# Mixture-of-experts step: the order in which the experts are computed is worked out on the chip from their row counts

## The edit

Among experts 1 to 31, those with more than one block (M of them) and those with one (S) get a key: 2 S (r + 1) for the r-th with several blocks, (M + 1)(2 r + 1) for the r-th with one, both counted from r = 0; expert 0 gets 0, and the expert's number breaks ties. The place of an expert is the number of keys not above its own, less one; the block table, the running block counts and the loads go by place. This is computed with a few small matmuls and VectorE operations between the counts and the tables, and the products that make the tables move into the first block, behind its first unit. One of the two products that put the sample rows into PSUM bank 4 comes earlier. The loop of the loads reads one more value for each expert, the expert's number.

```diff
--- before.py
+++ after.py
@@ -75,7 +75,7 @@
               ("expert", np.broadcast_to(i[None, :NE], (P, NE))),
               ("eps", np.full((P, 1), EPS)), ("qscale", np.full((P, 1), -0.5 * np.log(128.0))),
               ("thr", np.broadcast_to(64.0 * np.arange(1, 5)[None, :], (P, 4))),
-              ("eid", np.arange(P)[:, None] % NE)]
+              ("eid", np.arange(P)[:, None] % NE), ("later", np.arange(P)[:, None] % NE > 0)]
     at, out = 0, []
     for name, a in parts:
         CONST[name] = (at, a.shape[1])
@@ -267,7 +267,10 @@
         logitT = moe(TOK)
         posT = moe(TOK)
         gmT = moe(TOK)
-        cnt = moe(16)
+        cnt = moe(32)
+        keys = moe(NE)
+        not_after = moe(NE)
+        place = moe(NE)
         Eb = moe(SLOTS)
         Eb3 = moe(SLOTS // 2).bitcast(BF16)
         Eb3f = moe(SLOTS)
@@ -495,10 +498,11 @@
             w2 = t["moe_w2"][0].rearrange("e (u p k) n -> (e u) p k n", u=2, p=P)
             with sp.Fori(0, NE - 1) as e:
                 through = sp.value_load(tab[0:1, bass.ds(96 + e, 1)], min_val=1, max_val=MAXB)
+                expert = sp.value_load(tab[0:1, bass.ds(129 + e, 1)], min_val=1, max_val=NE - 1)
                 for u in range(6):
                     s = uslot[u]
                     sp.wait_ge(used[s], through)
-                    src = w1[bass.ds(e * 4 + 4 + u, 1)] if u < 4 else w2[bass.ds(e * 2 + 2 + u - 4, 1)]
+                    src = w1[bass.ds(expert * 4 + u, 1)] if u < 4 else w2[bass.ds(expert * 2 + u - 4, 1)]
                     sp.dma_start(unit_dst(u), src.rearrange("a p k n -> p (a k) n")).then_inc(landed[s], 16)
 
             wg = t["ple_gate_w"][0].rearrange("(k p) n -> p k n", p=P)
@@ -988,8 +992,9 @@
             for tt, (t0, tn) in enumerate(TILES):
                 m = mm(ps[0:NE, 4, 0:1], mask[0:tn, tt, :], cst("ones", tn, 1), tt == 0, tt == 2)
             m.then_inc(sem("rank_done"), 1)
-            pe.wait_ge(sem("blocks_ready"), 1)
-            mm(ps[0:NE, 4, 8:9], cst("tri", NE, NE), cnt[0:NE, 4:5], True, True).then_inc(sem("through_done"), 1)
+            pe.wait_ge(sem("order_ready"), 2)
+            mm(ps[0:NE, 4, 8:10], cst("before", NE, NE), cnt[0:NE, 10:12], True, True)
+            mm(ps[0:NE, 4, 12:14], cst("ones", NE, NE), cnt[0:NE, 10:12], True, True).then_inc(sem("rank_done"), 1)
             pe.wait_ge(sem("rank_ready"), 3)
             for tt, (t0, tn) in enumerate(TILES):
                 pe.transpose(ps[0:NE, 5, t0:t0 + tn], pos[0:tn, tt, :], ident[0:tn, 0:tn])
@@ -997,13 +1002,29 @@
             m.then_inc(sem("rankT_done"), 1)
 
             select_first()
-            pe.wait_ge(sem("E_ready"), 1)
+            def fill_samples(g):
+
+                return mm(ps[64 * g:64 * g + 64, 4, :], ident[0:64, 0:64], x[0:64, 2, 512 * g:512 * g + 512], True, True)
+
+            pe.wait_ge(sem("order_ready"), 3)
             pe.wait_ge(sem("rankT_ready"), 2)
-            for tt, (t0, tn) in enumerate(TILES):
-                mm(ps[0:tn, 7, SLOTS * tt:SLOTS * tt + SLOTS], posT[0:NE, t0:t0 + tn], Eb[0:NE, :], True, True)
-                mm(ps[0:tn, 7, 256 + SLOTS * tt:256 + SLOTS * tt + SLOTS], gmT[0:NE, t0:t0 + tn], Eb[0:NE, :], True, True)
-            mm(ps[0:1, 7, 192:256], cst("eid", NE), Eb[0:NE, :], True, True)
-            mm(ps[0:1, 7, 448:480], cnt[0:NE, 5:6], ident[0:NE, 0:NE], True, True).then_inc(sem("perblock_done"), 1)
+            mm(ps[0:NE, 7, 448:480], keys[0:NE, :], cst("ident", NE, NE), True, True).then_inc(sem("rank_done"), 1)
+            fill_samples(0)
+            pe.wait_ge(sem("order_ready"), 4)
+            mm(ps[0:NE, 7, 480:481], not_after[0:NE, :], cnt[0:NE, 4:5], True, True)
+            mm(ps[0:NE, 7, 481:482], not_after[0:NE, :], cst("ones", NE, 1), True, True).then_inc(sem("rank_done"), 1)
+
+            def tables():
+
+                pe.wait_ge(sem("E_ready"), 1)
+                pe.wait_ge(sem("rankT_ready"), 3)
+                for tt, (t0, tn) in enumerate(TILES):
+                    mm(ps[0:tn, 7, SLOTS * tt:SLOTS * tt + SLOTS], posT[0:NE, t0:t0 + tn], Eb[0:NE, :], True, True)
+                    mm(ps[0:tn, 7, 256 + SLOTS * tt:256 + SLOTS * tt + SLOTS], gmT[0:NE, t0:t0 + tn], Eb[0:NE, :], True, True)
+                mm(ps[0:1, 7, 192:256], cnt[0:NE, 14:15], Eb[0:NE, :], True, True)
+                mm(ps[0:1, 7, 448:480], cnt[0:NE, 5:6], place[0:NE, :], True, True)
+                mm(ps[0:1, 7, 480:512], cst("eid", NE), place[0:NE, :], True, True).then_inc(sem("perblock_done"), 1)
+
             def turn_rows(value):
                 pe.wait_ge(sem("xsel_ready"), value)
                 for j in range(4):
@@ -1064,6 +1085,8 @@
                             for g in range(2):
                                 c0 = 1024 * part + 512 * g
                                 m = mm(ps[64 * g:64 * g + 64, bank, :], xselT[:, k, :], w[:, kk, c0:c0 + 512], k == 0, False)
+                        if part == 0 and u == 0:
+                            tables()
                         if part:
                             m.then_inc(used[s], 1)
 
@@ -1104,9 +1127,7 @@
                         following = next_expert()
                 return following
 
-            for g in range(2):
-                m = mm(ps[64 * g:64 * g + 64, 4, :], ident[0:64, 0:64], x[0:64, 2, 512 * g:512 * g + 512], True, True)
-            m.then_inc(sem("pgT_done"), 1)
+            fill_samples(1).then_inc(sem("pgT_done"), 1)
             hidden_first()
             pe.wait_ge(sem("bias_moved"), 32)
             pe.wait_ge(sem("bias_chain"), 5)
@@ -1156,7 +1177,7 @@
                         m.then_inc(sem("hT_done"), 1)
 
             pe.wait_ge(sem("router_in"), 16 * 8)
-            pe.wait_ge(sem("rankT_ready"), 3)
+            pe.wait_ge(sem("rankT_ready"), 4)
             for tt in range(2):
                 for g in range(2):
                     q = 32 * (2 * tt + g)
@@ -1805,7 +1826,9 @@
             ch.link(dve.tensor_copy(cnt[q, 8:9], ps[q, 4, 0:1]))
             ch.link(TS(cnt[q, 0:4], cst("thr", NE), cnt[q, 8:9], None, ALU.is_lt))
             ch.link(dve.tensor_reduce(cnt[q, 9:10], cnt[q, 0:4], AX.X, ALU.add))
-            TS(cnt[q, 4:5], cnt[q, 9:10], 1.0, None, ALU.add).then_inc(sem("blocks_ready"), 1)
+            ch(TS(cnt[q, 4:5], cnt[q, 9:10], 1.0, None, ALU.add))
+            STT(cnt[q, 10:11], cnt[q, 9:10], 0.0, cst("later", NE), ALU.is_gt, ALU.mult).then_inc(sem("order_ready"), 1)
+            STT(cnt[q, 11:12], cnt[q, 9:10], 0.0, cst("later", NE), ALU.is_equal, ALU.mult).then_inc(sem("order_ready"), 1)
             for tt, (t0, tn) in enumerate(TILES):
                 R = slice(0, tn)
 
@@ -1816,34 +1839,49 @@
             for tt, (t0, tn) in enumerate(TILES):
                 m = TS(Psel1[0:tn, tt, :], cst("slot", tn, SLOTS), pos[0:tn, tt, 0:1], None, ALU.is_equal)
             m.then_inc(sem("psel_ready"), 1)
-            dve.wait_ge(sem("through_done"), 1)
-            dve.wait_ge(sem("blocks_ready"), 1)
-            ch.link(dve.tensor_copy(cnt[q, 5:6], ps[q, 4, 8:9]))
-            ch.link(TT(cnt[q, 6:7], cnt[q, 5:6], cnt[q, 4:5], ALU.subtract))
+            dve.wait_ge(sem("rank_done"), 2)
+            dve.wait_ge(sem("order_ready"), 2)
+            ch.link(dve.tensor_copy(cnt[q, 24:30], ps[q, 4, 8:14]))
+            ch(TS(cnt[q, 16:17], cnt[q, 24:25], 1.0, cnt[q, 29:30], ALU.add, ALU.mult))
+            ch(TS(cnt[q, 18:19], cnt[q, 25:26], 2.0, 1.0, ALU.mult, ALU.add))
+            ch.link(TS(cnt[q, 20:21], cnt[q, 28:29], 1.0, None, ALU.add))
+            ch(STT(cnt[q, 18:19], cnt[q, 18:19], cnt[q, 20:21], cnt[q, 11:12], ALU.mult, ALU.mult))
+            ch.link(STT(cnt[q, 16:17], cnt[q, 16:17], 2.0, cnt[q, 10:11], ALU.mult, ALU.mult))
+            ch.link(TT(cnt[q, 22:23], cnt[q, 16:17], cnt[q, 18:19], ALU.add))
+            STT(keys[q], cnt[q, 22:23].broadcast_to([NE, NE]), float(NE), cst("eid", NE).broadcast_to([NE, NE]), ALU.mult, ALU.add).then_inc(sem("order_ready"), 1)
+            dve.wait_ge(sem("rankT_done"), 1)
+            dve.tensor_copy(gmT[q], ps[q, 7, 0:TOK]).then_inc(sem("rankT_ready"), 1)
+            dve.tensor_copy(posT[q], ps[q, 5, 0:TOK]).then_inc(sem("rankT_ready"), 1)
+            dve.wait_ge(sem("rank_done"), 3)
+            dve.wait_ge(sem("order_ready"), 3)
+            TS(not_after[q], ps[q, 7, 448:480], keys[q, 0:1], None, ALU.is_ge).then_inc(sem("order_ready"), 1)
+            dve.wait_ge(sem("rank_done"), 4)
+            ch.link(dve.tensor_copy(cnt[q, 12:14], ps[q, 7, 480:482]))
+            ch(dve.tensor_copy(cnt[q, 5:6], cnt[q, 12:13]))
+            ch.link(TT(cnt[q, 6:7], cnt[q, 12:13], cnt[q, 4:5], ALU.subtract))
             ch.link(TS(cnt[q, 7:8], cnt[q, 6:7], float(SLOTS), None, ALU.mult))
-            ch.link(TS(Eb3f[q], cst("block", NE), cnt[q, 5:6], None, ALU.is_lt))
-            ch.link(STT(Eb[q], cst("block", NE), cnt[q, 6:7], Eb3f[q], ALU.is_ge, ALU.mult))
-            for i in range(3):
```

(18 more changed lines are left out.)

## What the kernel has to compute

```python
def moe_ffn(h, router_w, router_b, w1, b1, w2, b2):      # h: 320 rows of 1024 (256 prompt, 64 sample)
    logits = h.astype(jnp.float32) @ router_w.astype(jnp.float32) + router_b.astype(jnp.float32)
    top_vals, top_idx = lax.top_k(logits, TOP_K)             # 4 of 32 experts
    gates = jax.nn.softmax(top_vals, axis=-1).astype(h.dtype)
...
    def expert_block(args):
        xe, e = args
        hid = xe @ w1[e] + b1[e]                             # w1[e]: 1024 x 2048
        gate = jnp.minimum(hid[:, :D_EXPERT], SWIGLU_LIMIT)
        up = jnp.clip(hid[:, D_EXPERT:], -SWIGLU_LIMIT, SWIGLU_LIMIT)
        act = gate * jax.nn.sigmoid(SWIGLU_ALPHA * gate) * (up + 1.0)
        return act @ w2[e] + b2[e]                           # w2[e]: 1024 x 1024
...
def hybrid_layer(x, p, s0, conv_buf, lw):
...
    x = x + mixed @ lw['w_out']
    h2 = rmsnorm(x, lw['norm2_g']).reshape(B * L, D)
    x = x + moe_ffn(h2, lw['router_w'], lw['router_b'], lw['moe_w1'], lw['moe_b1'],
                    lw['moe_w2'], lw['moe_b2']).reshape(B, L, D)
    h3 = rmsnorm(x, lw['norm3_g'])
    x = x + jax.nn.sigmoid(h3 @ lw['ple_gate_w']) * (p.astype(x.dtype) @ lw['ple_w'])
```

## The kernel as it stood

| what | value |
|---|---|
| time of the profiled execution; its span | 1640.53 us; 1638.7 us |
| PE, PEld, DVE, ACT, POOL busy | 97%, 46%, 32%, 20%, 6% |
| chain that ended last, over the whole span | PE 74%, DMA 21% (20% is the expert weights), DVE 3% |
| chain from 600 us to the end, by line | PE products 61.8%, DMA of the expert weights 31.8% |
| issues of expert weights | 192 of 2048 KB, 19.2 us to landing (median) |
| DMA rate while it runs without a break | 427 to 431 GB/s |
| first block's clamp (the end of its `w1` products) | 598.97 us |
| DMA share from 1329 to 1358, and from 1358 to 1387 us | 0.54, 0.98 |
| tables written by VectorE (end of the last of them) | 581.15 us |
| the tables' small VectorE operations on 32 partitions | 0.14 to 0.27 us each |
| granted clock of TensorE from 600 us to 1561 us | 1.00 |

### Profiler output for the unedited kernel

The page is one execution under the profiler, slowest core; times in us unless marked ns, Lnnn a source line. Parts: engine busy times, 40 slices in busy tenths (PEclk is TensorE's granted clock), DMA queues, the critical chain, the costliest instruction groups (busy, mean ns, idle before and its releaser), DMA issues.

```text
span 1638.7 us, 21626 instructions
## 1 busy us (share of the span) xinstructions
PE 1586.7 (97%) x8645; PEld 747.7 (46%) x8646; DVE 521.3 (32%) x1113; ACT 327.5 (20%) x529; POOL 105.1 (6%) x150
## 2 busy tenths in 40 slices
PE   6999999999999999999999999999999999999998
PEld 4667776676575533333333333333333333333333
DVE  3665323134561432222222222212222122222233
ACT  2224222122410231111111111111111111111123
POOL 1321202011102030000000000000000000000000
PEclk9999999999899989999999999999999999999999
DMA  5234221216583759996999999999999988949940
GB/s 164 105 114 133 97 74 60 96 63 207 167 255 139 286 224 429 428 429 264 427 429 428 428 428 429 428 429 429 427 429 428 429 352 342 430 195 423 430 152 32
DMA packets 72240, 477.62 MB, mean 291 GB/s; under 512 B 7994, under 2 KB 18803, under 8 KB 47539
## 3 DMA queue, kind: packets, MB, share of 16 engines
q1 hardware_dynamic: 69718, 468.04, 70.0%
q0 software_dynamic: 2480, 8.98, 1.9%
HBM read 470.12 MB, written 6.62 MB: 291 GB/s over the span
## 4 chain that ended last, share of the span: by engine, by line
PE 74%; DMA 21%; DVE 3%; issue 1%; ACT 0%; SPq 0%; DVEq 0%
PE ps L644 70%; DMA arena<-in_moe_w 20%; PE ps L1010 1%; PE ps L1085 1%; PE ps L1030 1%; DMA arena<-in_w_in 1%; DVE arena L1612 1%; DVE arena L1646 0%; DVE arena L1609 0%; PE ps L721 0%; DVE arena L1650 0%; DVE arena L1676 0%; DVE arena L1658 0%; DVE arena L1656 0%; PE ps L835 0%
## 5 line engine op out<-in xcount | busy, mean ns | idle before, releaser
L644 PE MATMUL ps<-arena 128*64 128x512 f32 (+9 forms) x8056 | 1494.9, 463 | 33.1 <-DMA arena<-in_moe_w 15.1
L644 PEld LDWEIGHTS ps<-arena 128*64 128x64 f32 (+7 forms) x8056 | 673.8, 143 | 812.9 <-issue 595.4
L1867 DVE TENSOR_SCALAR arena<-ps 128x512 f32<-128x512 f32 x35 | 24.2, 692 | 354.2 <-PE ps L644 354.2
L1411 ACT ACTIVATE arena<-arena 128x512 f32<-128x512 f32 x35 | 22.1, 632 | 413.2 <-DVE arena L1867 413.2
L1417 ACT ACTIVATE arena<-ps,arena 128x512 bf16<-128x512 f32 x35 | 24.1, 690 | 283.4 <-PE ps L644 283.4
L1880 DVE SCALAR_TENSOR_TENSOR arena<-ps,arena 128x512 f32<-128x512 f32 x35 | 26.3, 751 | 126.9 <-ACT arena L1417 126.9
L1836 DVE TENSOR_TENSOR arena<-ps,arena 128x512 f32<-128x512 f32 x36 | 24.9, 692 | 128.9 <-PE ps L1010 128.9
L1875 DVE TENSOR_REDUCE arena<-ps 128x1 f32<-128x320 f32 x35 | 17.2, 492 | 95.7 <-PE ps L1030 95.7
L1411 ACT ACT_TABLE_LOAD x35 | 44.9, 1283 | 0.6
L1396 ACT ACTIVATE arena<-ps 128x512 f32<-128x512 f32 x36 | 21.6, 600 | 108.6 <-PE ps L644 108.6
L1496 DVE SCALAR_TENSOR_TENSOR arena<-arena 128x344 f32<-128x344 f32 x48 | 35.6, 741 | 1.7
(11 more groups left out here) (257 smaller groups left out, 717.5 us busy)
## 6 DMA issues: line engine op xcount, KB each, us to landing
arena<-in_moe_w SPq DMA_DIRECT2D x192, 2048.0 KB, 19.2
arena<-in_w_in SPq DMA_DIRECT2D x16, 2048.0 KB, 11.0
arena<-in_state_delta POOLq DMA_DIRECT2D x16, 512.0 KB, 6.3
arena<-in_w_proj_a SPq DMA_DIRECT2D x2, 2048.0 KB, 11.2
out_sd_s<-arena SPq DMA_DIRECT2D x8, 512.0 KB, 5.7
arena<-in_w_proj_b SPq DMA_DIRECT2D x2, 2048.0 KB, 11.3
arena<-in_w_out SPq DMA_DIRECT2D x2, 2048.0 KB, 7.8
arena<-in_ple_gate_w SPq DMA_DIRECT2D x2, 2048.0 KB, 15.1
```

Of the source, the lines that this page charges most:

```text
L644: return pe.matmul(out, lhsT, rhs, start=first, stop=last, skip_group_check=True)
L1411: ACTF(s_sb, g_sb, ACT.Sigmoid, scale=ALPHA).then_inc(sem("glu_sig_ready"), 1)
L1867: TS(g_sb, ps[:, GATE_B, :], LIMIT, None, ALU.min).then_inc(sem("glu_gate_ready"), 1)
```

## Forecast, written ahead of the run

The prediction took the expert loop to be bound by TensorE (27.76 us per block) while weights are ahead, and by the DMA (29.39 us) once the lead is used up. Sum: 1639.1 - 13.5 + 0.8 = 1626.4 us, range 1620.5 to 1632.5.

## Measured

About level: a run takes 0.45% less time than it did.

The changed kernel takes 1631.02 us (median of 10 runs, 1629.25 to 1634.18) against 1639.56 us for the kernel before beside it (10 runs). The ratio is 0.9955, 95% interval 0.9944 to 0.9966: 8.5 us faster, inside the range of the prediction, but 4.6 us above its point.

What follows compares the result with a forecast made beforehand.

Steps and rivals of the forecast that it cites:

- What bounds the loop: Expert loop: TensorE takes 27.76 us per block, the DMA 29.39; each one-block expert costs 1.63 us of lead, two-block experts return lead.
- 6.3 us lost in the loop: Expert loop after the change: of 19.8 us lost to loads some 6.3 remain, 4.5 in the first stretch, 1.8 in the middle.
- No loss behind the last double: Last stretch of one-block experts, behind the third two-block expert: seven experts don't run dry at all, no loss counted.
- The allowance for the ordering, +0.8 us: Before the first block: some ten ordering operations and two VectorE-TensorE turns, mostly hidden behind row selection and first gate products; 0.8 us allowed.
- - 13.5: Expert loop: the gain from spreading three two-block experts among the one-block ones, 13.5 us.
- The outcome that was given a chance of 0.87: Whole kernel: faster by over 0.5%, chance 0.87; within 0.5% had 0.10, slower 0.03.

## Review

### Why the prediction was right about the loop and missed the end

The main cause of the outcome is twofold: the spread of the experts with two blocks took 13.7 us out of the expert loop (963.5 to 949.8 us), and 8.4 us of that came back behind the loop (76.2 to 84.6 us), as a wait of 5.2 us for the embedding weights and 3.2 us of slower products behind it. Another 2.2 us came off ahead of the first block.

**What bounds the loop: right.** The forecast had it that a one-block expert keeps TensorE busy for 27.7 us and the load queue for 29.4 us, so that each spends 1.6 us of the lead by which the weights land ahead of their use, and that an expert with two blocks (a double), whose second block needs no load, restores the lead. Before, TensorE waited for weights in 13 experts in a row, between about 960 and 1336 us. After, it waits in five: three ahead of the first double, one ahead of each of the two others. The forecast was 6.3 us lost in the loop, 4.5 ahead of the first double and 1.8 ahead of the others; it was 6.6 from the first clamp to the last, and 4.8 and 2.0 read from block to block. (At the forecast's own 1.63 us per step, three steps and two halves make 4.9 and 1.6; the difference is too small to matter.) With the doubles moved four experts later, the loop grew by 6.4 us and TensorE waited in four more steps, 1.6 us each; with all the ordering work but the old order the loop was 963.5 us, as before, so its gain is the order's alone.

**No loss behind the last double: this step failed.** The forecast's sum took the stretch behind the last double as free, since seven experts don't use up the lead. No product of an expert waited there, that much held. But it stopped at the last expert, and the kernel goes on: 5 MB of embedding and gate weights follow on the same queue, and the lead left over has to cover them too. Behind three experts, as before, the embedding weights landed about 2 us before TensorE came to wait for them; behind seven they landed at 1565.1 us, and TensorE had stood ready since 1559.9. It waited 5.2 us, and from 1566 to 1572 us the granted clock was 0.52, which cost another 3.2. The term missing from the sum was +8.4 us. With the 1 MB embedding load issued ahead of the gate loads it landed at 1554.8 us, the granted clock stayed at 1.00, the end was 76.0 us and the kernel took 1619.4 us (four runs; by the profiled spans the gain over the kernel after is 8.6 us). The same exchange in the kernel before brought nothing (1640.5 against 1639.1 us). With only three experts behind the last double the wait went too and the end was 75.4 us, though the median stayed at 1630.6 us, since TensorE then waited in more steps ahead of the first double. The Trainium skill, page "DMA: Bandwidth & Descriptors", section "Queues, rings and completion order", has it that each DMA engine consumes the descriptors of a ring in ring order; that the small load came 10.3 us sooner when issued first agrees.

**The allowance for the ordering, +0.8 us: wrong in sign.** The forecast added 0.8 us for the work, ahead of the first block, that puts the experts in order. The first clamp came 2.2 us earlier instead, and 2.4 us earlier with all the ordering work but the old order. The tables (expert of each block, running block counts) do come later, their last write ends at 584.06 us instead of 581.15, but the first block isn't bound by them. In the traces of the new kernels it hangs on the splitting of the normalised rows by ScalarE and GpSimd, some 13 us of GpSimd work. In the trace of before that splitting starts at 581.43 us, behind both products that put the sample rows into PSUM; with one of them moved ahead it starts at 579.41 us. An earlier router isn't the reason: in the four traces with the moved products the 16 transposes ahead of the router's products start anywhere from 552.9 to 554.5 us, and the splitting always at 579.2 to 579.4; in the two traces without them it starts at 581.4 and 581.7. The moved sample product accounts for only a part. From the end of the turn of the selected rows (their transposes) to the splitting it is 1.1 us with one sample product there; with both it was 2.0 us in the trace of before, at a granted clock of 0.50 to 0.56, and 1.3 us in the trace of the same kernel with the two tail loads exchanged, mostly at 1.00. The rest is the turn itself, which starts at 577.3 to 577.6 us with the moved products and at 578.6 and 579.6 without; the products that make the tables no longer stand ahead of it. None of the moves was tried alone, so how the 2 us divide among them stays open.

**The whole.** The forecast 1626.4 us is 1639.1 - 13.5 + 0.8; the profiled spans say -13.7 - 2.2 + 8.4 = -7.5 us, and the medians -8.5 us. The range (1620.5 to 1632.5) held 1631.0 by luck: it was wide enough for a term of 8.4 us that was not in the sum. The outcome that was given a chance of 0.87, more than 0.5% faster, didn't come; the kernel is 0.45% faster.

### What to carry to other kernels

Where loads and products have nearly the same length per step, keep an account of the lead: what each step spends (here 1.6 us), what a step without a load of its own restores, and for how many steps the full buffers last (here seven to eight, an estimate from the seven one-block experts between two doubles, which ended with one wait that cost about 1 us). Carry it on to the last load of the queue, not to the end of the loop: a change that spends the lead evenly also arrives at the tail with less of it, and what is queued there is then on the path. Issue there first what is used first; here this turned a gain of 8.5 us into one of 19.7 by the medians, and one of 7.5 into 16.1 by the profiled spans. And let the engine wait for a load only behind the work that doesn't need it.

### What was not expected of the hardware

The cost of a late load is more than the wait: 5.2 us of waiting were followed by 46 products that took 13.2 us instead of about 10, the first half of that time at a granted clock of 0.50 to 0.52. Shorter idle times can do it too, and not in every execution: behind idle times of 1.1 and 0.9 us near the end, with 0.7 us of products between them, the same 16 products took 5.2 to 5.4 us in four of the six profiled executions and 3.65 us in the two others.

The three small casts on VectorE behind the tables took 0.61 us before and 2.56 us after, where they had moved next to GpSimd's work, which starts at 580.62 us; three copies of 32x320 took 2.85 us before and 6.37 after. In the kernel after (VectorE, in order of time):

```profile
580.23 2.56 DVE L1877 CAST arena<-arena 32x64 bf16<-32x64 f32 x3 [0.16 <-DVE arena L1874]
...
585.13 6.37 DVE L1891 COPY arena<-arena 32x320 f32<-32x320 f32 x3 [1.07 <-issue]
```

In the kernel before:

```profile
573.25 0.61 DVE L1827 CAST arena<-arena 32x64 bf16<-32x64 f32 x3
...
582.21 2.85 DVE L1853 COPY arena<-arena 32x320 f32<-32x320 f32 x3 [1.07 <-issue]
```

Within the groups the step falls where GpSimd starts. In the kernel after, two casts take 0.18 us each and the third, which starts at 580.66 us, 2.13. In the kernel before, where GpSimd starts at 582.64 us, two copies take 0.32 us each and the third 2.18; after, all three start beside GpSimd and take 2.02 to 2.17. One instruction of GpSimd takes 2.1 to 2.4 us there. That GpSimd is the reason was not tested by a run; nothing was lost by it here, since the first block waited for something else.

The loads at the end, rows of 2 KB cut out of the gate weights, ran at about 386 GB/s (1556 to 1560 us), while the expert weights, in rows of 8 KB and more, ran at 428. So the account of the lead has to add some 10% to the last loads; whether the length of the rows is the reason was not tested.
